# Values of the retention layer turned and stored token-major in the product stage; rotation on GpSimd, norms on ScalarE, one sample-state update per score chunk

## Chip, core and metric

The kernel runs on one core of one Trainium2 chip. The metric is the device time of one launch in microseconds (us), by its median over runs. All operands are float32; a large product is done as three passes over high and low halves (XH·WH + XL·WH + XH·WL), where the halves are made in the kernel from the loaded weights and activations.

## What is computed

Two layers for 512 prompt tokens and 64 sample tokens (8 sequences of 8), together T = 576 columns: differential attention with a paged cache, then retention. The change concerns the second layer and what leads up to it:

```python
proj = h @ w_in                                  # q 2048 | k 2048 | v 4096 | gate 4096 columns
q = rotate(q, pos); k = rotate(k, pos) * RET_K_DIM ** -0.5      # x1*cos - x2*sin, x1*sin + x2*cos
# prompt: 4 chunks of 128 tokens for each of 8 heads (keys 256 wide, values 512 wide)
scores = einsum('bhid,bhjd->bhij', q, k) * decay
o = einsum('bhij,bhje->bhie', scores, v) + einsum('bhid,bhde->bhie', q, s_prev) * decay_q
s_new = g**c * s_prev + einsum('bhjd,bhje->bhde', k_dec, v)
# sample: the same with one chunk of 8 tokens and a loaded state for each of 8 sequences
y = x + rms_norm((o * rsqrt(mean(o*o) + eps) * silu(gate)) @ w_out)
```

The states after the last chunk, for the prompt and for each sample sequence, are outputs as well.

## The kernel before

Activations stand in memory feature-major: 128 partitions of features, tokens along the row. The kernel goes through these stages, all from one Python plan:

- attention, to about 1620 us;
- `norm_between`: the norm between the layers and the first input projections of layer 1 (6 column steps of 32 projection tiles), to about 1790 us. GpSimd recombines the normed activations there in four `x_rec` operations, which VectorE's `x_mix` wait for;
- the products, to about 2672 us: 40 pairs of weight columns (256 columns each) of the input projection of layer 1, each made with 7 products in place of 8 (`Products.product`), whose results ScalarE and VectorE drain into `staged`, a buffer with two places of 256 features by 576 tokens. When the first product of the next pair is issued, the pair is stored to the DRAM tensor `retention_inputs`, feature-major. The weights come in by `load_quads`, are summed (`quad_sum`) and split (`quad_split`) on VectorE and ScalarE two products ahead;
- `layer_one`, to about 3550 us: the retention of the eight heads, interleaved with 656 projection tiles. A tile is six matmuls of 288 columns; the first 128 tiles project the last head's remaining columns, the others are the output projection, whose weights come in chunks of eight tiles: `load_w` (SyncE queue), `split_w` (ScalarE copies the high half to WH, VectorE subtracts it into WL), `project` (TensorE), `evacuate` (VectorE adds the result to `x_rows`);
- a final norm.

The order is written out by hand. The plan is one list of `Stage` objects; each engine runs the stages that have work for it, strictly in the list's order, and waits on semaphores whose counts (`before`, `done`, `after`) follow from the list. In `layer_one` one tile is issued per slot, and `retention_work` gives each stage of a head a slot: head h begins at slot BASE + 64 h, so a head's period is 64 tiles, and its early loads and its late gates lie in the slots of its neighbours. One head's work there is:

- `load_v4`: the values, feature-major, from `retention_inputs`; `natural` with what = "r": TensorE turns them into token-major `rvn` (20 transposes of 128x128 per head, in six groups at slots 0 to 9), with a ScalarE copy out of PSUM behind each group;
- `rope`: the rotation of queries and keys, four VectorE operations for each (L2133 to L2138), slots -12 to -3;
- `rs_keys`, `pad_rows`, `rs_mask`: the sample's scores, eight small DMAs issued by ScalarE (L1722, L1723) that lay its keys and values out in zero-padded rows, and its masks;
- `ret_scores`, `ret_out`, `ret_state`: four prompt chunks, nine slots apart, from slot 15;
- `ret_rstd`, `ret_norm` (L2195, VectorE), `gate` (TensorE transposes, VectorE product, L2216) and `store_ret`: norm, gating and store of the five token tiles, slots 48 to 70;
- `rs_out` (slot 56): the sample's output from its loaded states; `rs_state` (slots 65, 69, 73, 77): four groups of four state updates, each TensorE into PSUM banks 4 to 7 and four VectorE operations out of them (L2203); `store_state` after them. Slots 65 to 77 are slots 1 to 13 of the next head.

TensorE's matmuls are at L1230, its transposes at L1233. `area` is the name of the shared SBUF region in which all of these buffers lie, `low_banks` are the PSUM banks of the projection, `high_banks` the other ones. GpSimd does only small powers (L2319) in this layer.

Of the kernel before, what the change touches and what calls it, by code (L numbers as in the profile page):

```python
# [92 lines left out]
def adds(s):  # L93
# [14 lines left out]
    if k == "evacuate":  # L108
        return {f"proj{a['cb']}_drained": 1, **({f"mixed_out{a['hh']}": 16} if a.get("row") is not None and a["cb"] and a["pieces"][-1][2] == T else {})}
    if k == "load_quads":  # L110
        return {f"quads_in{a['r']}": 16}
# [10 lines left out]
    if k == "rope":  # L122
        return {"rotated": 1} if a["part"] == 2 else {}
# [8 lines left out]
    if k == "store_x":  # L132
# [42 lines left out]
        "ret_rstd": {"o_var": 1, "o_rstd": 1}, "ret_norm": {"o_normed": 1},  # L175
# [3 lines left out]
        "load_v4": {"v4_in": 16}, "load_g4": {"g4_in": 16}, "silu_g": {"g_ready": 1},  # L179
# [33 lines left out]
class Projections:  # L213

    def __init__(self, shift=0):
        self.shift = shift
        self.chunks, self.tiles, self.at, self.drains, self.stores = [], [], 0, {}, {}
# [19 lines left out]
    def load(self, n):  # L237
        return [Stage("load_w", slot=(n + self.shift) % 2, **self.chunks[n])] if n < len(self.chunks) else []

    def tile(self):  # L240
# [5 lines left out]
        if i == 2 and n + 1 < len(self.chunks):  # L246
            out += [Stage("split_w", slot=(n + 1 + self.shift) % 2)] + self.load(n + 3)
# [240 lines left out]
BASE = 8  # L488


class Products:
# [35 lines left out]
    def product(self, m):  # L527
# [8 lines left out]
        if i == 0 and n:  # L536
            out += self.store(n - 1)
# [8 lines left out]
def layer_one_inputs(prods, after):  # L546

    out = []
    for m in range(prods.count):
        out += (prods.split(m + 2) if m else []) + prods.product(m) + after.get(prods.count - m, [])  # L550
# [3 lines left out]
def retention_loads(h, stored):  # L554
    rows = lambda *steps: [(stored, h, s) for s in steps]
    return dict(q=Stage("load_qk", which=0, stored=rows(0)), k=Stage("load_qk", which=1, stored=rows(1)),
                v=Stage("load_v4", stored=rows(2, 3)), g=Stage("load_g4", stored=rows(4, 5)))


def retention_work(h, stored):  # L560
# [6 lines left out]
    if h:  # L567
        put(-40, loads["v"])
        put(-20, loads["q"], loads["k"])
        put(-14, Stage("load_head"))  # L570
        for k in range(8):
            put(22 + 3 * k, Stage("load_state", b=2 * (k % 4) + k // 4))
    for which in range(2):
        for part in range(3):
            put(-12 + (8 if h == 0 else 0) + 5 * which + 2 * part, Stage("rope", which=which, part=part))
# [3 lines left out]
    put(10, loads["g"])  # L579
    put(24, Stage("silu_g"))  # L580
    put(13, Stage("rs_keys"))
    put(14, Stage("pad_rows"))
    put(22, Stage("rs_mask"))
    for c in range(4):
        put(15 + 9 * c, Stage("ret_scores", c=c))
        put(18 + 9 * c, Stage("ret_out", c=c))
        put(19 + 9 * c, Stage("ret_state", c=c))
    put(49, Stage("store_state_p"))
    put(48, Stage("ret_rstd", t=0, n=4))
    for t in range(4):  # L590
        put(51 + t, Stage("ret_norm", t=t))
        put(54 + 3 * t, Stage("gate", t=t))
        put(57 + 3 * t, Stage("store_ret", t=t))
    put(56, Stage("rs_out"))
    put(59, Stage("ret_rstd", t=4, n=1))
    put(63, Stage("ret_norm", t=4))
    put(67, Stage("gate", t=4))
    put(70, Stage("store_ret", t=4))
    for g in range(2):
        for e in range(2):  # L600
            put(65 + 4 * (2 * g + e), Stage("rs_state", g_=g, e=e))
        for j in range(4):
            put(73 + 8 * g + 2 * j, Stage("store_state", b=2 * j + g))
    kt = CH * (h % 2)
    put(96 if h == 0 else 84, Stage("load_x", part=h % 2, kt=kt, row=CH * h, width=T, layer=1))
    for k in range(CH):
        put(105 + 4 * k, Stage("split_x", part=h % 2, kt=kt + k, width=T))
# [6 lines left out]
def layer_one(proj, stored):  # L614

    at = {}
    for h in range(HEADS):
# [5 lines left out]
               norm_last(last))  # L623
    out = []
# [64 lines left out]
def norm_between(proj, prods):  # L689
# [6 lines left out]
    rec = lambda q, buf: [Stage("x_rec", q=q, buf=buf)]  # L696
    at = {3: lambda: n.transpose(2), 4: lambda: n.square(3), 8: lambda: n.scale(3), 12: lambda: n.square(4), 20: lambda: n.transpose(3),
          24: lambda: n.scale(4), 36: lambda: n.transpose(4), 40: lambda: rec((0, 0), 2) + rec((1, 0), 4) + rec((1, 1), 3) + rec((0, 1), 1),
# [1695 lines left out]
```

## Time and profile before

| | us |
|---|---|
| median of 3 runs (3670.4, 3679.14, 3679.67) | 3679.14 |
| the profiled execution | 3678.48 |
| its span, first to last instruction | 3675.8 |
| TensorE busy in the span | 3404.7 (93%) |
| VectorE busy | 2191.4 (60%) |
| ScalarE busy | 1093.5 (30%) |
| GpSimd busy | 100.1 (3%) |

The profile follows one execution. TensorE's busy share is an average over stages with different limits, so the stretches are read apart: in the product stage and in the retention layer. Idle time of TensorE is listed by the engine and the line that it waited for; idle time of another engine costs nothing by itself. The granted clock of TensorE over the span was 0.976 of the full 2.4 GHz, and it is not the same in all stretches.

### The profile page before, as it was taken

The page shows a single profiled execution, that of the slowest core. Times are in us where ns is not written, and L with a number is a line of the kernel's source. Part 1 is how long each engine was busy: PE and PEld are TensorE (multiplying, and loading weights), DVE is VectorE, ACT ScalarE, POOL GpSimd, SP SyncE. Part 2 cuts the span into 40 slices and gives each one's busy share as a digit, 9 for nine tenths or more (in the row PEclk, how much of TensorE's full clock was granted, in tenths as well). Part 3 has the DMA queues.
Part 4 walks back from the last instruction along what each step waited for, and adds up shares of the span by engine and source line. Part 5 has one row for each costly group of instructions (what it writes and reads, how often), then busy time and mean ns, then how long its engine had stood idle before and what let it go on. Part 6 is the DMA issues. An engine that isn't in the chain of part 4 may idle for free.

```text
span 3675.8 us, 65361 instructions
## 1 busy us (share of the span) xinstructions
PE 3404.7 (93%) x25284; PEld 3005.9 (82%) x25284; DVE 2191.4 (60%) x3311; ACT 1093.5 (30%) x1606; POOL 100.1 (3%) x91
## 2 busy tenths in 40 slices
PE   7999999999999998888999999999988888888897
PEld 7988887787788777687999999999976666666687
DVE  4466566656656665265677777677734445555565
ACT  4222222222222322133433333333322322222223
POOL 1000000000000000022000000000000000000000
PEclk9999999999999999999999999999999999999999
DMA  5466888788788877644233333333355545555444
GB/s 179 152 208 214 286 268 266 252 288 268 258 274 284 277 257 246 197 164 159 89 118 118 124 130 124 124 119 118 117 170 199 174 150 176 196 198 191 165 157 144
DMA packets 497126, 698.18 MB, mean 190 GB/s; under 512 B 37041, under 2 KB 295218, under 8 KB 493682
## 3 DMA queue, kind: packets, MB, share of 16 engines
q1 hardware_dynamic: 419010, 593.18, 49.4%
q10 hardware_dynamic: 77392, 100.55, 7.7%
q8 instruction: 201, 3.29, 0.4%
q0 software_dynamic: 416, 0.28, 0.1%
q14 instruction: 107, 0.88, 0.1%
HBM read 593.36 MB, written 98.96 MB: 188 GB/s over the span
## 4 chain that ended last, share of the span: by engine, by line
PE 80%; DVE 10%; issue 4%; DMA 3%; ACT 2%; SPq 1%; DVEq 0%; POOL 0%; ACTq 0%; POOLq 0%
PE low_banks L1230 53%; PE high_banks L1230 25%; PE high_banks L1233 3%; DVE WL L1849 2%; DVE area L2203 2%; DMA area<-in_cache_v 1%; ACT WH L1534 1%; SPq L1135 1%; DVE area L1945 1%; DVE x_rows L1871 1%; DMA WR<-in_w_in_ret 1%; ACT XH L1534 0%; ACT area L1591 0%; DVE area L2134 0%; DVE XL L1854 0%
## 5 line engine op out<-in xcount | busy, mean ns | idle before, releaser
L1230 PE MATMUL low_banks<-XH,WH 128*128 128x288 f32 (+2 forms) x4632 | 1143.3, 314 | 59.2 <-DVE WL L1849 32.1
L1230 PE MATMUL low_banks<-XH,WL 128*128 128x288 f32 (+2 forms) x4632 | 1075.6, 300 | 0.0
L1230 PE MATMUL low_banks<-XL,WH 128*128 128x288 f32 (+2 forms) x4632 | 1074.8, 300 | 0.0
L1230 PEld LDWEIGHTS low_banks<-XH,WH 128*128 128x128 f32 x4632 | 782.6, 193 | 195.6 <-issue 140.1
L1230 PEld LDWEIGHTS low_banks<-XL,WH 128*128 128x128 f32 x4632 | 785.7, 193 | 0.0
L1230 PEld LDWEIGHTS low_banks<-XH,WL 128*128 128x128 f32 x4632 | 785.3, 193 | 0.0
L1230 PE MATMUL high_banks<-area 128*32 128x256 f32 (+9 forms) x4720 | 637.7, 471 | 66.1 <-issue 14.1
L1230 PEld LDWEIGHTS high_banks<-area 128*32 128x32 f32 (+3 forms) x4720 | 273.7, 139 | 292.7 <-issue 212.7
L1849 DVE TENSOR_TENSOR WL<-WR,WH 128x1024 fp32r<-128x1024 f32 x273 | 347.2, 1272 | 272.1 <-ACT WH L1534 266.1
L1534 ACT ACTIVATE WH<-WR 128x1024 fp32r<-128x1024 f32 x273 | 288.2, 1056 | 483.8 <-PE low_banks L1230 401.0
L1945 DVE STREAM_TRANSPOSE area<-area 128x512 f32<-128x512 f32 x512 | 334.9, 691 | 113.2 <-PE high_banks L1230 64.9
L1534 ACT ACTIVATE area<-high_banks 128x512 f32<-128x512 f32 (+2 forms) x224 | 118.5, 535 | 845.9 <-PE high_banks L1233 585.1
L2085 DVE TENSOR_TENSOR WL<-area,WH 128x1024 fp32r<-128x1024 f32 x187 | 229.2, 1225 | 143.6 <-ACT WH L1534 141.4
L1534 ACT ACTIVATE WH<-area 128x1024 fp32r<-128x1024 f32 x188 | 199.9, 1063 | 258.3 <-DVE area L2079 151.1
L1233 PE MATMUL high_banks<-eye_sb,area 128*128 128x128 f32 (+2 forms) x984 | 163.7, 288 | 121.8 <-DVE area L2203 56.1
L1233 PEld LDWEIGHTS high_banks<-eye_sb,area 128*128 128x128 f32 (+2 forms) x984 | 120.8, 146 | 149.0 <-issue 109.8
L2079 DVE TENSOR_TENSOR area<-area 128x1024 f32<-128x1024 f32 x160 | 196.1, 1226 | 21.4 <-DVE third L2085 0.5
L1230 PE MATMUL high_banks<-mixes,WH 128*128 128x288 f32 x864 | 172.6, 294 | 0.0
L1230 PE MATMUL low_banks<-mixes,WH 128*128 128x288 f32 x848 | 169.4, 294 | 0.0
L2085 DVE TENSOR_TENSOR third<-area,third 128x1024 fp32r<-128x1024 f32 x93 | 114.0, 1226 | 88.0 <-ACT third L1534 87.1
L2319 POOL TENSOR_TENSOR area<-area,power 128x1 f32<-128x1 f32 (+4 forms) x67 | 52.8, 789 | 3524.0 <-DVE area L1820 3102.3
L1591 ACT ACTIVATE area<-low_banks 128x288 f32<-128x288 f32 (+2 forms) x192 | 78.9, 411 | 225.1 <-PE low_banks L1230 218.0
(178 smaller groups left out, 3184.4 us busy)
## 6 DMA issues: line engine op xcount, KB each, us to landing
area<-in_cache_k SPq DMA_DIRECT2D x512, 256.0 KB, 4.7
area<-in_cache_v SPq DMA_DIRECT2D x512, 256.0 KB, 5.3
area<-in_w_in_ret SPq DMA_DIRECT2D x161, 512.0 KB, 5.8
WR<-in_w_in_attn SPq DMA_DIRECT2D x136, 512.0 KB, 5.5
out<-area ACTq DMA_DIRECT2D x73, 512.0 KB, 3.9
WR<-in_w_out_ret SPq DMA_DIRECT2D x66, 512.0 KB, 3.9
area<-in_state_ret SPq DMA_DIRECT2D x64, 512.0 KB, 9.5
retention_inputs<-area ACTq DMA_DIRECT2D x48, 576.0 KB, 2.9
```

What stands on the lines that cost most here:

```text
L1135: sp.dma_start(Vr[t:128:GROUP, half * GROUP:(half + 1) * GROUP, :], cv[page, :, pair * 512:(pair + 1) * 512].rearrange("a (o j) n -> j (a ...
L1230: return nc.tensor.matmul(out, a, b, start=start, stop=stop, skip_group_check=True)
L1233: return nc.tensor.matmul(out, a, ident[0:n, 0:n], start=True, stop=True, is_transpose=True, skip_group_check=True)
L1534: return nc.scalar.activation(out, in_, ACT.Copy, scale=scale)
L1591: last = nc.scalar.activation(dst[:, lo:hi], bank[2 * cb + b][:, 0:hi - lo], f)
L1849: v.tensor_tensor(WL[:, slot, :, :], spare_chunk if spare else WR[:, slot, :, :], WH[:, slot, :, :].bitcast(f32), SUB).then_inc(sem["w_lo" ...
L1871: last = v.tensor_tensor(dst[:, lo:hi], bank[2 * cb + b][:, 0:hi - lo], dst[:, lo:hi], ADD)
L1945: v.transpose(KTs[:, :, 128 * (u % 2) + 32 * pp:128 * (u % 2) + 32 * pp + 32], Kr[:, slot, :].rearrange("p (m i) -> p m i", i=32)).then_in ...
L2079: v.tensor_tensor(to, a, b, op).then_inc(sem["quad_sums"], 1)
L2085: v.tensor_tensor(lo, quad(r, what), hi.bitcast(f32), SUB).then_inc(sem["w_lo"], 1)
L2203: v.scalar_tensor_tensor(out=mine, in0=mine, scalar=decay8[:, g:g + 1], in1=bank[4 + j][:, :], op0=MUL, op1=ADD).then_inc(sem[f"drained{4 ...
L2319: nc.gpsimd.tensor_tensor(out, a, power[0:R, 0:n], ALU.pow).then_inc(sem[name], 1)
```

## The change

1. **Values.** After product 0, 1 and 2 of the next pair, a pair that holds value columns is turned on TensorE straight from `staged` (`turn_v`, PSUM banks 6 and 7), copied by ScalarE into `vstage` and, after product 3, stored by two DMAs of ScalarE's queue (`store_v`) into a new DRAM tensor `retention_values`, token-major; its feature-major store goes away. That is 12 pairs of heads 1 to 6, and one of head 0, whose other pair is turned among the last projection tiles of `norm_between`. Head 7's are turned in the first slots of `layer_one`. In the retention, `load_rvn` loads `rvn` as it is needed, and the six `natural` groups per head with their ScalarE copies are gone.
2. **Rotation.** `rope` is five GpSimd operations for each of queries and keys (3 of 576 elements per partition become 4, with one of 1152), at slots -13 and -12.
3. **Norm.** `ret_norm` is a ScalarE copy with a scale (`o_scaled`), at the slots it had.
4. **Sample.** `rs_out` moves from slot 56 to 21, each `rs_state` group to five slots behind a chunk's `ret_state` (24, 33, 42, 50). The even `store_state` go to 37 to 43, the odd ones to 55 to 61, the loads of the next states to -12 to -3 and 4 to 13. The gates come in the order 4, 0, 1, 2, 3 (slots 55, 58, 61, 64, 67).
5. **Small moves.** `rs_keys` 13 to 9, `pad_rows` 14 to 10, `rs_mask` 22 to 17, `silu_g` 24 to 22, the gate's load 10 to 8, BASE 8 to 16 (`load_x` and `split_x` earlier in turn). In `norm_between` the four `x_rec` move from tile 40 to tile 104, each `x_mix` waits for its own. Two of the first three weight chunks of `layer_one` get spare buffers, so that they load during the products. SBUF is laid out anew for all of this.

```diff
 class Products:
...
+        if n and self.pairs[n - 1][2] is not None:
+            h, hh = self.pairs[n - 1][2]
+            if i < 3:
+                out.append(Stage("turn_v", j=i, o=1 - n % 2))
+            if i == 3:
+                self.stores[mixed_row(h, 2 + hh)] = Stage("store_v", h=h, hh=hh)
+                out.append(self.stores[mixed_row(h, 2 + hh)])
+        elif i == 0 and n:
             out += self.store(n - 1)
...
 def retention_work(h, stored):
...
+        put(-13 + which, Stage("rope", which=which))
...
-    for hh in range(2):
-        for j in range(3):
-            put(5 * hh + 2 * j, Stage("natural", what="r", hh=hh, j=j))
...
+        put(24 + 9 * c - (c == 3), Stage("rs_state", g_=c // 2, e=c % 2))
...
+            def turn_v(g, j, o):
+                for d in ("proj0_drained", "proj1_drained", "half_act", "half_dve"):
+                    pe.wait_ge(sem[d], c.before(d))
+                n = 6 + j % 2
+                free(n)
+                for t, R in TILES[2 * j:2 * j + 2]:
+                    for cb in range(2):
+                        at = (t % 2) * 256 + cb * 128
+                        last = tr(bank[n][0:R, at:at + 128], staged[:, 2 * o + cb, t * 128:t * 128 + R])
                 last.then_inc(sem[f"full{n}"], 1)
...
+            def store_v(g, h, hh):
+                for n in ("drained6", "drained7"):
+                    act.wait_ge(sem[n], c.before(n))
+                cols = slice(512 * h + 256 * hh, 512 * h + 256 * hh + 256)
+                act.dma_start(values_d[0:SEQ, cols].rearrange("(t p) n -> p t n", p=128), vstage[:, 0:4, :]).then_inc(sem["vn_out"], 16)
+                act.dma_start(values_d[SEQ:T, cols], vstage[0:SMP, 4, :]).then_inc(sem["vn_out"], 16)
...
+            def ret_norm(g, t):
+                act.wait_ge(sem["o_rstd"], c.before("o_rstd"))
+                copy(oN[:, t, :], oN[:, t, :], scale=rst[:, 5 + t:6 + t]).then_inc(sem["o_scaled"], 1)
...
+            def rope_(g, which):
+                mine = (rqT, rkT)[which]
...
+                tt = nc.gpsimd.tensor_tensor
+                o.link(tt(rt[:, 0, :], mine[:, 1, :], sin[:, 0, :], MUL))
+                o.link(tt(rt[:, 1, :], mine[:, 0, :], sin[:, 0, :], MUL))
+                o.link(tt(mine[:], mine[:], cos.broadcast_to([128, 2, T]), MUL))
+                o.link(tt(mine[:, 0, :], mine[:, 0, :], rt[:, 0, :], SUB))
+                tt(mine[:, 1, :], mine[:, 1, :], rt[:, 1, :], ADD).then_inc(sem["rotated"], 1)
```

**TensorE among the products.** Before, one product's matmuls (`third` is a split weight, XL and XH the activations) run into the next one's (`mixes`, WH) with nothing between:

```order
L1230 MATMUL low_banks<-XL,third 128x288
L1230 MATMUL low_banks<-XH,third 128x288 x2
L1230 MATMUL low_banks<-XL,third 128x288
L1230 MATMUL low_banks<-XH,third 128x288
L1230 MATMUL high_banks<-mixes,WH 128x288 [waits mix_lo,half_dve,w_lo]
L1230 MATMUL high_banks<-mixes,WH 128x288
```

At the same kind of place in the changed kernel, where the pair before holds values:

```order
L1255 MATMUL low_banks<-XL,third 128x288
L1255 MATMUL low_banks<-XH,third 128x288
L1258 MATMUL high_banks<-eye_sb,area 128x128 [waits half_dve,half_act,drained6,proj1_drained,proj0_drained]
L1258 MATMUL high_banks<-eye_sb,area 128x128 x3
L1255 MATMUL high_banks<-mixes,WH 128x288 [waits mix_lo,half_dve,w_lo]
L1255 MATMUL high_banks<-mixes,WH 128x288
```

Four transposes with a wait for `half_act` and `half_dve`, the drains' counts, stand now between two products.

**TensorE around a sample-state update.** Before (in a head's first slots), the update's four matmuls (`128x512`) stand among transposes of the next head's values, which wait for the same banks (`drained7`):

```order
L1233 MATMUL high_banks<-eye_sb,area 128x128 [waits drained7,v4_in]
L1233 MATMUL high_banks<-eye_sb,area 128x128 x3
L1230 MATMUL low_banks<-XH,WH 128x288 [waits proj0_drained,x_lo,w_lo]
L1230 MATMUL low_banks<-XH,WH 128x288
L1230 MATMUL low_banks<-XL,WH 128x288 x2
L1230 MATMUL low_banks<-XH,WL 128x288 x2
L1230 MATMUL high_banks<-area 128x512 [waits drained6,drained5,drained7,drained4,kz_ready]
L1230 MATMUL high_banks<-area 128x512 x3
L1230 MATMUL low_banks<-XH,WH 128x288 x2
L1230 MATMUL low_banks<-XL,WH 128x288 x2
L1230 MATMUL low_banks<-XH,WL 128x288 x2
L1233 MATMUL high_banks<-eye_sb,area 128x128 [waits drained7,v4_in]
```

Now it stands right behind a chunk's scores (the `128x128` rows; the two transposes turn that chunk's keys) and three tiles ahead of `ret_out`:

```order
L1255 MATMUL high_banks<-area 128x128 [waits drained4]
L1255 MATMUL high_banks<-area 128x128
L1258 MATMUL high_banks<-eye_sb,area 128x128 [waits drained5]
L1258 MATMUL high_banks<-eye_sb,area 128x128
L1255 MATMUL low_banks<-XH,WH 128x288 x2
L1255 MATMUL low_banks<-XL,WH 128x288 x2
L1255 MATMUL low_banks<-XH,WL 128x288 x2
L1255 MATMUL high_banks<-area 128x512 [waits drained6,drained5,drained7,drained4,kz_ready]
L1255 MATMUL high_banks<-area 128x512 x3
...
L1255 MATMUL high_banks<-area 128x512 [waits rvn_in,qd_ready,drained6,drained5,drained4]
```

No transposes of values follow the update any more; the scores ahead of it and the output behind it use its banks instead.

**ScalarE around `pad_rows`.** Before, the eight small DMAs stand behind the copy of the sample's keys (`64x256`), and the next operation is the copy of a chunk's keys (`128x256`):

```order
L1534 ACTIVATE area<-high_banks 64x256 [waits padded_in,full5]
L1722 DMA area<-area 16x256 [waits full6,full5,full7,full4,drained7,kz_ready,drained5]
L1723 DMA area<-area 16x512
...
L1723 DMA area<-area 16x512
L1753 DMA out<-area 128x2x512 [waits drained6,drained7,drained5,drained4]
L1534 ACTIVATE area<-high_banks,area 128x256 [waits full5]
```

Now:

```order
L1568 ACTIVATE area<-high_banks 64x256 [waits padded_in,full5,w_used]
L1770 DMA area<-area 16x256 [waits full6,full5,full7,full4,rvn_in,kz_ready,drained5]
L1771 DMA area<-area 16x512
...
L1771 DMA area<-area 16x512
L1568 ACTIVATE WH<-WR 128x1024 [waits w_used,w_in1]
L1568 ACTIVATE area<-high_banks,area 128x256 [waits full5,proj0_full,w_hi]
```

A weight chunk's high half (`WH<-WR`) now stands right behind the eight DMAs.

## Rows read from the trace of the kernel before

**Rows 1.** Windows: stretch, its length, busy us of PE, PEld, DVE, ACT, POOL, clock, DMA
```profile
1800.00:2660.00 860.00, 860.00 (x6503) 860.00 (x6502) 609.82 (x619) 316.87 (x348) 0.00 (x0) 1.00 0.36 121
2763.20:3519.10 755.90, 635.74 (x3893) 510.05 (x3893) 394.84 (x618) 187.55 (x315) 20.92 (x14) 0.94 0.53 180
```
**Rows 2.** Waits of PE from 2763.2 to 3519.1: total us, times, longest
```profile
PE high_banks L1233 <- DVE area L2203: 55.6, 27, 3.3
PE high_banks L1233 <- DVE area L2195: 21.1, 7, 3.6
PE high_banks L1233 <- DVE area L2216: 14.9, 7, 2.4
...
PE high_banks L1230 <- DVE area L2157: 7.7, 7, 1.1
```
**Rows 3.** Timeline of PE, 3085 to 3121: start, busy, operation, idle before
```profile
3093.49 0.60 PE L1233 MATMUL high_banks<-eye_sb,area 128*128 128x128 f32 x4
3093.84 0.51 PE L1230 MATMUL low_banks<-XH,WH 128*128 128x288 f32 x2
...
3105.68 1.02 PE L1233 MATMUL high_banks<-eye_sb,area 128*128 128x128 f32 x4 [1.98 <-DVE area L2203]
3106.35 0.83 PE L1230 MATMUL low_banks<-XH,WH 128*128 128x288 f32 x2
...
3109.77 0.38 PE L1233 MATMUL high_banks<-eye_sb,area 128*64 128x128 f32 x2
3109.91 0.50 PE L1230 MATMUL low_banks<-XH,WH 128*128 128x288 f32 x2
```
**Rows 4.** Timeline of ACT, 3118 to 3150 (ACTq: DMAs issued by ScalarE)
```profile
3133.95 0.54 ACTq L1722 DMA_DIRECT2D area<-area  x1
...
3138.36 0.61 ACTq L1723 DMA_DIRECT2D area<-area  x1
...
3141.99 0.60 ACT L1731 ACTIVATE area<-high_banks 128x512 f32<-128x512 f32 x1
...
3142.57 1.05 ACT L1534 ACTIVATE WH<-WR 128x1024 fp32r<-128x1024 f32 x1
...
3147.84 2.13 ACT L1634 ACTIVATE area<-area 128x2304 f32<-128x2304 f32 x1 [4.22 <-PE low_banks L1230]
```
**Rows 5.** Chain that ended last, around 2730: five projection tiles in a row
```profile
2729.72 3.98 PE low_banks L1230 x30
```
**Rows 6.** Groups of DVE by line and shape, 2763.2 to 3519.1: busy, mean ns
```profile
L1849 DVE TENSOR_TENSOR WL<-WR,WH 128x1024 fp32r<-128x1024 f32 x56 | 68.6, 1226 | 116.6 <-ACT WH L1534 116.3
...
L2138 DVE TENSOR_TENSOR area<-area 128x1152 f32<-128x1152 f32 x14 | 19.0, 1357 | 0.4
...
L2195 DVE TENSOR_SCALAR area<-area 128x512 f32<-128x512 f32 x35 | 16.3, 482 | 0.5
L2134 DVE TENSOR_TENSOR area<-area 128x576 f32<-128x576 f32 x13 | 9.9, 758 | 0.4
```
**Rows 7.** Timelines of POOL at 1655 and of all engines at 1672 to 1676
```profile
1660.98 0.54 POOL L2319 TENSOR_TENSOR area<-area,power 64x1 f32<-64x1 f32 x1 [5.35 <-DVE area L1820]
...
1672.97 5.13 POOL L2365 TENSOR_TENSOR area<-XH,XL 128x2304 f32<-128x2304 f32 x1 [11.46 <-DVE XL L2286]
...
1674.46 4.73 DVE L1849 TENSOR_TENSOR WL<-WR,WH 128x1024 fp32r<-128x1024 f32 x1 [1.56 <-ACT WH L1534]
```
**Rows 8.** DMA issues from 2976 to 3085: KB each, median us to landing
```profile
out<-area ACTq DMA_DIRECT2D x9, 512.0 KB, 3.9
...
area<-in_state_ret SPq DMA_DIRECT2D x8, 512.0 KB, 10.3
```
**Rows 9.** Timeline of all engines at 2656, where one product begins and the last one drains
```profile
2656.24 3.34 PE L1230 MATMUL high_banks<-mixes,third 128*128 128x288 f32 x24
...
2656.66 0.46 DVE L2096 TENSOR_TENSOR area<-high_banks,area 128x288 f32<-128x288 f32 x1
```
**Rows 10.** Waits of all engines from 1668 to 1725: total us, times, longest
```profile
PE low_banks L1230 <- DVE WL L1849: 14.6, 6, 5.2
```

More of the change, by code:

```diff
@@ L122, in adds @@
     if k == "rope":
[L123 removed]
+        return {"rotated": 1}
     if k == "load_x_tile":
@@ L237, in load @@
     def load(self, n):
-        return [Stage("load_w", slot=(n + self.shift) % 2, **self.chunks[n])] if n < len(self.chunks) else []
+        return [Stage("load_w", slot=(n + self.shift) % 2, spare=self.spares.get(n), **self.chunks[n])] if n < len(self.chunks) else []
     def tile(self):
@@ L246, in tile @@
         if i == 2 and n + 1 < len(self.chunks):
-            out += [Stage("split_w", slot=(n + 1 + self.shift) % 2)] + self.load(n + 3)
+            out += [Stage("split_w", slot=(n + 1 + self.shift) % 2, spare=self.spares.get(n + 1))] + self.load(n + 3)
         for cb, kinds in after:
@@ L576, in retention_work @@
-    for hh in range(2):
-        for j in range(3):
-            put(5 * hh + 2 * j, Stage("natural", what="r", hh=hh, j=j))
[L579 to L583, printed above, removed]
+        put(-13 + which, Stage("rope", which=which))
+    put(8, loads["g"])
+    put(22, Stage("silu_g"))
+    put(9, Stage("rs_keys"))
+    put(10, Stage("pad_rows"))
+    put(17, Stage("rs_mask"))
+    put(21, Stage("rs_out"))
@@ L623, in layer_one @@
                norm_last(last))
+    for hh in range(2):
+        at = merge(at, turn_values(proj.stores, HEADS - 1, hh, hh, [32 * hh + t for t in (36, 39, 42, 46)]))
     out = []
@@ L707, in norm_between @@
     at.update({158: lambda: prods.sum(0, "s1"), 166: lambda: prods.sum(0, "s3"), 185: lambda: prods.split(0), 190: lambda: prods.split(2)})
+    turns = turn_values(proj.stores, 0, 0, 0, (164, 167, 170, 174))
     for t in range(6 * 32):
-        out += at[t]() if t in at else []
+        out += (at[t]() if t in at else []) + turns.get(t, [])
         out += proj.tile()
     out += prods.split(1)
+    late = turn_values(proj.stores, 0, 1, 1, (0, 1, 2, 3))
+    prods.late_turn = [late[m][0] for m in range(4)]
     return out
@@ L812, in plan @@
     stored = Stored(proj, prods, last)
-    begun = last.load(0), last.load(1)
-    begun[0][0].a["spare"] = begun[1][0].a["behind_products"] = True
-    opening = {9: [Stage("load_rope")], 4: begun[0], 2: begun[1]}
+    last.spares = {0: 0, 1: 1}
+    begun = [last.load(n) for n in range(3)]
+    begun[1][0].a["behind_products"] = begun[2][0].a["behind_products"] = True
+    opening = {9: [Stage("load_rope")], 4: begun[0] + begun[1], 2: begun[2]}
     inputs = layer_one_inputs(prods, opening)
@@ L820, in plan @@
     at = inputs.index(prods.mm[prods.count - 1])
[L821 to L822 removed]
+    inputs[at:at] = [Stage("split_w", slot=1, spare=0)]
+    inputs += [Stage("relay_area"), Stage("pads")] + [Stage("load_state", b=2 * (k % 4) + k // 4) for k in range(8)]
     segs += [Segment(inputs), Segment(layer_one(last, stored))]
```

207 lines of the change are left out of this document (103 added, 104 removed).

## The prediction, made before the changed kernel ran

> **What bounds the kernel now.** I read the stretches first [rows 1]. In the product stage TensorE is busy for all of its 860 us at clock 1.00, so anything added to it there is paid in full. In the retention layer, over the 755.9 us from the sample's output of head 0 to that of head 7, which is seven head periods of 108.0 us, it is busy for 635.7 us: 120.2 us idle, 17.2 us per head. The mean clock there is 0.94. Clock has two levels, 2.4 and 1.2 GHz, so a mean of 0.94 stands for 0.06 x 755.9 = 45 us lost, or 0.38 us for each idle us. That the loss hangs on the idle time is seen in one row pair: behind a wait of 1.98 us a tile's first pair of matmuls took 0.83 us, against 0.51 us elsewhere [rows 3]. I therefore price an idle us in this layer at 1.38 us.
>
> Next, what the idle time waits for [rows 2]. The state updates' way out of PSUM (L2203) holds up transposes for 55.6 us, the product with the gate (L2216) for 14.9 us; most of these transposes are the next head's values, which need the same banks. The gates' transposes wait 21.1 us for the norms (L2195), the sample's scores 7.7 us for the keys (L2157). These four make 99 of the 120 us; all of them lie between a head's slot 51 and the next one's slot 13. VectorE is only 52% busy over the stretch: it is late in that place, not full.
>
> **The change part by part.** The sum is made against the profiled execution, 3678.48 us, which is 0.7 us below the median of the three runs; the measurement of this kernel can tell about 0.3% (11 us) from no change.
>
> *Transposes of values.* A group of four takes 93.84 - 93.49 = 0.35 us of TensorE's time, one of two 0.14 us [rows 3]. A head has four of the one and two of the other, 1.7 us, and they leave the retention: 8 x 1.7 = 13.4 us at least. They come back in the products (below).
>
> *Waits removed.* With no transposes behind the state updates, the 55.6 + 14.9 us go, and the norms and the rotation leave VectorE: two operations of 1.36 and two of 0.75 us for each of queries and keys, and five of 0.48 us per head [rows 6], 10.8 us. The old cause is gone; I now ask what is late next, stage by stage in the new order. A tile is 3.98 / 5 = 0.80 us [rows 5].
>
> (a) ScalarE issues the eight DMAs of `pad_rows` at slot 10 in 5.0 us (133.95 to 138.97) [rows 4]. Behind them now stands the copy of a weight chunk (1.05 us) [rows 4], then VectorE's subtraction (1.23 us) [rows 6]; TensorE needs the chunk six tiles on, 4.8 us. With 0.8 us for hand-overs the chain takes 8.1 us: 3.3 us late, per head.
> (b) The state update at slot 24 waits for the copy of the chunk's keys, which stands behind `silu_g`, 2.13 us on ScalarE [rows 4], against two tiles and the scores: 1.2 us.
> (c) The first gate (slot 55) waits for ScalarE's norms, 0.60 us each by an operation of the same size [rows 4], behind a weight copy and a state store: 1.8 us, where the old norms cost 21.1 / 7 = 3.0 us.
> (d) `rs_keys` waits for the rotation. GpSimd's `x_rec` took 5.13 us for 2304 elements, 2.2 ns each, and its smallest operation 0.54 us [rows 7]. The rotation has 2 x 3456 elements in ten operations: 15.4 us, at most 15.4 + 10 x 0.54 = 20.8 us. From slot -13 to slot 9 there are 22 tiles, five gates' transposes and a few us of idle time, some 21 us. It just fits; the old wait was 1.1 us per head, I take 0.5, between 0 and 5.
> (e) Banks between a state update and the next `ret_out`: four drains of about 0.75 us against the update and three tiles, 0.7 us in all.
> (f) The second gate's product on VectorE needs a buffer whose store was queued on ScalarE's ring behind two state stores of 512 KB, 3.9 us each to landing [rows 8]: 1.0 us, between 0 and 5.
>
> Sum: 8.5 us per head where 17.2 stood. A head gains 8.7 x 1.38 + 1.7 = 13.7 us, seven heads 96 us; with head 0's transposes outside the stretch, 98 us.
>
> GpSimd and VectorE get into each other's way: while `x_rec` ran, the subtraction of a weight chunk, 1.23 us otherwise [rows 6], took 4.73 us [rows 7]. An operation of the rotation has a half or a quarter of `x_rec`'s elements, so it can hold such a subtraction up by 2.6 us at most, and the chunk's way through ScalarE and VectorE (2.6 us with hand-overs) has 4.8 us before it is needed. I take 0, at worst 3 x 0.4 us per head.
>
> The Trainium skill speaks against this part: "SBUF — State Buffer", section "Who interferes with whom", says the two engines take a shared port pair as an exclusive lock, the second one blocking until the first has finished; the 4.73 us agree. "GPSIMD Engine Reference", section 3.1, has an elementwise add on GpSimd at 1.96 times VectorE's time; by that ratio and VectorE's rows the rotation would take 16.5 us per head, and the sum would stay as it is.
>
> *Turned values in the products.* TensorE has no gap there, so all of it is paid. Three groups cost 0.35 + 0.35 + 0.14 = 0.84 us. Two of them (behind products 0 and 1) wait for drains of the product that has just ended; product 2 has no drain of its own. In the row pair the next product begins at 2656.24 and the last drain ends at 2656.66 + 0.46: 0.88 us that so far other matmuls cover [rows 9]. A pair then costs 2 x 0.88 + 0.84 = 2.6 us, and there are 13 (heads 1 to 6, and one of head 0): 34 us. Ends: 13 x 0.84 = 11 us if the drains are always done; if VectorE has just begun a sum of 1.23 us each time, 13 x (2 x 2.11 + 0.84) = 66 us. I take the row. ScalarE's copies and the two stores fill a queue that is busy for 37% of the time [rows 1] and that nobody waits for at once: nothing. Head 0's other pair and head 7's two are turned among projection tiles, three groups each at 0.84 us: 2.5 us.
>
> *`x_rec` moved.* Between 1668 and 1725 TensorE waits 14.6 us for weight chunks [rows 10]; a locked subtraction is 4.73 - 1.23 = 3.5 us late [rows 6, 7], and some two or three of these fall there, the rest of the wait being chunks that come late beside the quads' loads. At tile 104 the lock comes again, but away from those loads: -2 us, between -8 and +6. The two spare weight chunks help a transition whose wait is on the last store: 0, between -6 and +6.
>
> Sum: 3678.5 - 98 + 34 + 2.5 - 2 = 3615 us.
>
> **The rivals.**
>
> *A, the forecast*, half of the waits go, products pay 34 us: 3590 to 3645.
>
> *B, the new waits are hidden.* My (a) to (f) are read from an order by hand, and a wait in one place shortens the next. If only 3.5 us per head remain, the retention gives 7 x (13.7 x 1.38 + 1.7) = 144 us: 3678.5 - 146 + 34 = 3567 us. For it: no place of the new order holds five groups that want the same banks. Against: (a) is plain arithmetic.
>
> *C, most is eaten.* With 12.5 us per head still idle (a late state load of the sample, which needed 10.3 us to land [rows 8] and now has to be there 35 slots earlier in a head; a late store at (f)), the retention gives 7 x (4.7 x 1.38 + 1.7) = 57 us: 3678.5 - 59 + 36 = 3655 us. Products at their upper end come to the same, 3615 + 32 = 3647 us.
>
> *D, slower: the rotation becomes the bound.* `rs_keys` and all of a head's scores stand behind it, and TensorE cannot go round. If GpSimd's small operations with the lock take twice `x_rec`'s rate, 15.4 x 2 = 31 us against 21, every head waits 10 us more: 8 x 10 x 1.38 = 110 us, 3725 us. The change turns slower from about 6 us extra per head (8 x 6 x 1.38 = 66 us), that is, when the rotation takes 27 us or longer. Against: `x_rec`'s 2.2 ns per element held also while VectorE was working.
>
> *E, nothing to be told*, within 11 us of before: C with a little more on either side.
>
> The skill's ratio, weighed above, would give D only if it were twice as large; no rival of its own follows from it.
>
> **How the numbers follow.** A 0.55, B 0.17, C 0.16, D 0.07, E 0.05. The likeliest is A, 3615 us. The range goes from 3555 (B with a little less idle time) to 3665 us (C, and the products' upper end): out of it fall D, most of E and a small part of B. Faster by over 0.3%: A, B and most of C, 0.86. Within 0.3%: E and the rest of C, 0.07. Slower: 0.07.
>
> **What would show it.** In the profile of the changed kernel: the product stage some 35 us longer, with TensorE's waits for VectorE and ScalarE at the new transposes, about 26 of them at 0.9 us. Head periods of 94 us in place of 108, with 8 to 9 us idle each and a clock of about 0.97; a wait of about 3 us for the weight subtraction once per head (a); waits of the gates below 2 us (c). GpSimd busy for 15 to 21 us per head, done before `rs_keys`. It would be wrong if TensorE waits long for GpSimd or for `state_in`, if the waits at the products are over 1.5 us each, or if the weight subtraction beside the rotation takes longer than the chunk's slack.

## The result

| | before | changed |
|---|---|---|
| median of 7 runs, us | 3679.14 | 3657.83 |
| ratio, 95% interval | 1 | 0.9939 (0.9925 to 0.9952) |
| profiled span, us | 3675.8 | 3655.8 |
| clock granted over the span | 0.976 | 0.978 |

The change makes the kernel 0.6% faster, 21 us by the medians. The forecast was 64 us, 3615 us: the sign was right, the time lies inside the range given, and the size was missed by a factor of three. The twenty microseconds of the span are the sum of four stretches. Up to the first product the changed kernel is 3.5 us later (1783.0 before, 1786.5 now). The products take 39.6 us more. The seven head periods, from the sample's output of head 0 to that of head 7, take 60 us less. What lies around these periods is 3 us shorter. So the retention gave 60 us where 96 were expected, and the products took 39.6 where 34 were expected.

The windows show both. First the products of the kernel before, then the products and the seven periods of the changed one (columns as in [rows 1]):

```profile
1783.00:2672.10 889.10, 889.10 (x6720) 889.05 (x6720) 624.92 (x636) 326.93 (x359) 0.00 (x0) 1.00 0.36 122
```
```profile
1786.50:2715.20 928.70, 908.68 (x6850) 902.76 (x6850) 624.98 (x635) 343.47 (x397) 0.00 (x0) 1.00 0.35 117
2764.50:3460.50 696.00, 608.98 (x3768) 485.19 (x3768) 321.78 (x511) 190.65 (x312) 133.61 (x84) 0.95 0.60 199
```

A head's period is 99.4 us, against 108.0. TensorE is idle for 87 us of the 696, 12.4 us per head, where the prediction had 8.5 and the kernel before 17.2 [rows 1]. VectorE lost 73 us of work and GpSimd gained 113 us, as intended.

What TensorE waits for in these periods is no longer what it was [rows 2]. The state updates, 55.6 us before, are down to 0.5 us, so that part of the change did what it should. The gates' way out (L2248, the former L2216) rose from 14.9 to 27.3 us, and a new wait stands at the top, for VectorE's additions to `x_rows` (L1921):

```profile
PE low_banks L1255 <- DVE x_rows L1921: 30.5, 19, 3.5
PE high_banks L1258 <- DVE area L2248: 27.3, 7, 7.0
PE high_banks L1258 <- ACT area L1568: 11.8, 7, 2.5
PE high_banks L1255 <- issue: 6.5, 9, 1.1
...
PE high_banks L1255 <- DVE area L2210: 3.5, 6, 2.0
...
PE high_banks L1258 <- DVE area L2235: 0.5, 1, 0.5
```

Both of the first two lead to VectorE, which is busy for less than half of the stretch. So the next view is what VectorE itself waits for there. In the kernel before, its largest wait was 116 us for ScalarE's weight copies and its list of waits had no row for a DMA. Now the first row is one:

```profile
DVE area L2248 <- DMA gated_retention<-area: 109.7, 15, 10.3
DVE WL L1899 <- ACT WH L1568: 69.2, 23, 7.0
```

The product of a gate (L2248) writes into one of two buffers and waits until the store of that buffer's last tile has landed. The DMA view shows why this costs something now. KB each and median us from issue to landing of the gated stores, seven periods before, then after:

```profile
gated_retention<-area ACTq DMA_DIRECT2D x28, 256.0 KB, 2.3
gated_retention<-area ACTq DMA_DIRECT2D x7, 128.0 KB, 2.0
```
```profile
gated_retention<-area ACTq DMA_DIRECT2D x28, 256.0 KB, 7.2
gated_retention<-area ACTq DMA_DIRECT2D x7, 128.0 KB, 8.8
```

One head's gates in the timeline of TensorE, and the two VectorE operations behind them:

```profile
3117.25 0.66 PE L1258 MATMUL high_banks<-eye_sb,area 128*128 128x128 f32 x4 [1.67 <-ACT area L1568]
...
3129.67 0.63 PE L1258 MATMUL high_banks<-eye_sb,area 128*128 128x128 f32 x4 [3.30 <-DVE area L2248]
3131.78 0.82 PE L1255 MATMUL low_banks<-XH,WH 128*128 128x288 f32 x2 [1.49 <-DVE x_rows L1921]
...
3143.12 0.51 PE L1255 MATMUL low_banks<-XH,WH 128*128 128x288 f32 x2 [1.79 <-DVE x_rows L1921]
...
3154.41 0.51 PE L1255 MATMUL low_banks<-XH,WH 128*128 128x288 f32 x2 [1.80 <-DVE x_rows L1921]
```
```profile
3128.83 0.69 DVE L2248 TENSOR_TENSOR area<-high_banks,area 128x512 f32<-128x512 f32 x1 [8.78 <-DMA gated_retention<-area]
...
3139.57 0.69 DVE L2248 TENSOR_TENSOR area<-high_banks,area 128x512 f32<-128x512 f32 x1 [6.34 <-DMA gated_retention<-area]
```

The gate of token tile 0 waits 8.78 us for the store of the sample's tile; meanwhile TensorE stops at the gate of tile 2, whose PSUM bank is not free (3.30 us), and then at a projection whose result VectorE could not yet take away (1.49 us). The gate of tile 2 then waits 6.34 us for the store of tile 0, and TensorE loses another 1.79 us. These 6.6 us are item (f) of the prediction, priced there at 1.0 us with an upper end of 5. Over the seven periods it is the 27.3 us at the gates and some 18 of the 30.5 us for `x_rows`, about 6.5 us per head; the rest of the `x_rows` row is mainly item (a). The 1.80 us at 3154.41 is item (a), the chunk behind `pad_rows`, priced at 3.3 (VectorE waits there for the chunk's high half and takes the projection's result away late); the 1.67 us at 3117.25 is item (c), priced at 1.8.

How full the DMA engines are while gates are stored is in the last columns of the windows, the DMA share and GB/s. Two steps of 5 us with gated stores under way in the kernel before, then two in the changed one:

```profile
3090.00:3095.00 5.00, 5.00 (x41) 5.00 (x41) 3.50 (x6) 2.35 (x4) 0.00 (x0) 1.00 0.37 108
3095.00:3100.00 5.00, 2.71 (x22) 2.47 (x20) 4.86 (x7) 0.00 (x0) 1.59 (x1) 1.00 0.53 159
```
```profile
3120.00:3125.00 5.00, 5.00 (x41) 5.00 (x40) 0.06 (x1) 1.06 (x1) 4.76 (x4) 1.00 0.96 278
3130.00:3135.00 5.00, 3.51 (x16) 3.30 (x15) 3.08 (x6) 1.06 (x1) 0.00 (x0) 0.54 0.85 241
```

The products wait as foreseen, 26 times, 20.0 us in all. Half of the waits are put down to VectorE's drain (L2146). The other half, which the view calls "issue", stands at the first group, where ScalarE drains (in one pair the group begins at 2323.01 us, and ScalarE's drain ends at 2322.80):

```profile
PE high_banks L1258 <- DVE area L2146: 10.5, 13, 0.8
PE high_banks L1258 <- issue: 9.5, 13, 1.0
```

### The profile page after: what moved, and what is told of

It reads as the page before. It is cut to its first block, busy times and chain, and to the rows that moved or that the text cites. A ratio compares the mean times of both kernels' runs of the same rounds, so it can differ in the third digit from the quotient of the medians.

```text
span 3655.8 us, 65423 instructions
## 1 busy us (share of the span) xinstructions
PE 3402.1 (93%) x25284; PEld 3000.8 (82%) x25284; DVE 2118.9 (58%) x3207; ACT 1117.4 (31%) x1646; POOL 232.5 (6%) x171
## 4 chain that ended last, share of the span: by engine, by line
PE 76%; DVE 8%; DMA 6%; issue 4%; ACT 3%; ACTq 2%; SPq 1%; POOL 1%; DVEq 0%; POOLq 0%
PE low_banks L1255 49%; PE high_banks L1255 24%; DMA gated_retention<-area 3%; PE high_banks L1258 2%; DVE WL L1899 2%; DMA area<-in_cache_v 1%; ACT WH L1568 1%; SPq L1159 1%; DVE x_rows L1921 1%; DVE area L1995 1%; ACT area L1568 1%; ACTq L1771 0%; ACTq L1770 0%; ACTq L1803 0%; ACT XH L1568 0%
## 5 line engine op out<-in xcount | busy, mean ns | idle before, releaser
L1255 PE MATMUL high_banks<-area 128*32 128x256 f32 (+8 forms) x4720 | 631.3, 467 | 44.9 <-DMA area<-in_cache_v 13.6
L1255 PEld LDWEIGHTS high_banks<-area 128*32 128x32 f32 (+2 forms) x4720 | 274.0, 139 | 260.6 <-issue 190.0
L1899 DVE TENSOR_TENSOR WL<-WR,WH 128x1024 fp32r<-128x1024 f32 x272 | 357.8, 1315 | 219.6 <-ACT WH L1568 214.1
L1258 PE MATMUL high_banks<-eye_sb,area 128*128 128x128 f32 (+2 forms) x984 | 161.1, 285 | 88.5 <-DVE area L2248 27.3
L2351 POOL TENSOR_TENSOR area<-area,power 128x1 f32<-128x1 f32 (+3 forms) x67 | 43.2, 646 | 2333.5 <-DVE area L1870 1915.4
```

The lines of the kernel that those rows point to most:

```text
L1255: return nc.tensor.matmul(out, a, b, start=start, stop=stop, skip_group_check=True)
L1258: return nc.tensor.matmul(out, a, ident[0:n, 0:n], start=True, stop=True, is_transpose=True, skip_group_check=True)
L1899: v.tensor_tensor(WL[:, slot, :, :], WR[:, slot, :, :] if spare is None else spare_chunk[spare], WH[:, slot, :, :].bitcast(f32), SUB).then ...
L2351: nc.gpsimd.tensor_tensor(out, a, power[0:R, 0:n], ALU.pow).then_inc(sem[name], 1)
```

## The experiments

Each is the changed kernel with one edit, unless said otherwise. The gains below are differences of ratios to the kernel before (0.9939 for the changed one), times its 3680 us. A ratio's interval is about 6 us to either side, so a gain is known to about 8 us.

### One wait in the products

```diff
-                out.append(Stage("turn_v", j=i, o=1 - n % 2))
+                out.append(Stage("turn_v", j=i, o=1 - n % 2, made=self.drains[n - 1, 6]))
...
-                for d in ("proj0_drained", "proj1_drained", "half_act", "half_dve"):
+                for d in ("proj0_drained", "proj1_drained"):
                     pe.wait_ge(sem[d], c.before(d))
+                if made:
+                    for d in ("half_act", "half_dve"):
+                        pe.wait_ge(sem[d], c.after(made, d))
```

> The changed kernel (3657.8 us) with one wait altered: a turn of values in the products waits for the last drain of its own pair, which ended a product earlier, and no longer for the drain that was just issued. Theory (the wait is what costs): 26 waits of 0.71 and 0.81 us plus the restart of the matmul pipeline behind them go, about 24 us, to 3634 us, and a turned pair costs 0.84 us. Rival (breaking the stream of products costs, whatever is waited for): under 8 us gained, 3650 us or more.

Ratio 0.9868 (0.9851 to 0.9884): 26 us gained. TensorE is busy for the whole product stage again:

```profile
1792.00:2695.80 903.80, 903.80 (x6850) 903.24 (x6850) 624.87 (x635) 343.05 (x397) 0.00 (x0) 1.00 0.36 120
```

The stage is 25 us shorter than in the changed kernel (928.7) and 14.7 us longer than before (889.1), which is 1.13 us for each of the 13 turned pairs. So the turning itself is cheap, and the wait was the cost: it was for the drain of the product just issued, which writes the other half of `staged`.

### Whose traffic holds up the gated stores

Four kernels. The first issues the stores of the sample's states from SyncE's queue:

```diff
-                act.dma_start(st_out[g + b * HEADS], Sin[:, b, :].rearrange("p (e v) -> p e v", e=2)).then_inc(sem[f"state_out{b}"], 16)
+                sp.dma_start(st_out[g + b * HEADS], Sin[:, b, :].rearrange("p (e v) -> p e v", e=2)).then_inc(sem[f"state_out{b}"], 16)
```

> The changed kernel with the stores of the sample's states issued by SyncE instead of ScalarE, at the same slots. Theory (the gated stores stand behind 512 KB state stores in ScalarE's DMA queue): the gated stores land in about 2.3 us as before the change, VectorE's 110 us of waiting for them go, TensorE's 6.6 us per head at the gates shrink to about 1, 45 to 50 us gained, 3610 us. Rival (the DMA engines are full in this stretch, the queue does not matter): the gated stores still take 7 us, under 10 us gained. A third: SyncE's loads come late behind the stores' waits, no gain or a loss with TensorE waiting for the weights.

Ratio 0.9912 (0.9897 to 0.9927): 10 us gained, hardly more than the noise. The gated stores land no sooner, and VectorE still waits 90.5 us for them:

```profile
out<-area SPq DMA_DIRECT2D x56, 512.0 KB, 5.1
...
gated_retention<-area ACTq DMA_DIRECT2D x28, 256.0 KB, 7.3
...
gated_retention<-area ACTq DMA_DIRECT2D x7, 128.0 KB, 8.4
```

My first theory, that the stores stand in line behind the state stores of their own queue, falls. The Trainium skill could have told: "DMA: Bandwidth & Descriptors", section "Queues, rings and completion order", says that the queues of SyncE and ScalarE use the same 16 DMA engines, which take packets from them in turn; the 7.3 us agree.

The second moves the loads of the next states behind the gates:

```diff
-            put((-12, 4)[k // 4] + 3 * (k % 4), Stage("load_state", b=2 * (k % 4) + k // 4))
+            put((-1, 7)[k // 4] + 2 * (k % 4), Stage("load_state", b=2 * (k % 4) + k // 4))
```

> The changed kernel with the loads of the next head's sample states at slots -1 to 5 and 7 to 13 (were -12 to -3 and 4 to 13), so that they no longer run while the gates' results are stored. The queue theory has fallen: with the state stores on another queue the gated stores still took 7.3 us. Theory now (the DMA engines are shared with 512 KB loads and stores at that time): the gated stores land in 2.5 to 4 us, VectorE's 110 us of waiting for them fall below 40, 25 to 45 us gained, less up to 2 us per head for the sample's output waiting for its states: 3615 to 3635 us. Rival (the gated stores are slow by themselves or by the state stores): they still take 6 us or more, under 10 us gained.

Ratio 0.9877 (0.9859 to 0.9895): 23 us gained, just under the theory's 25 to 45, and the theory's reason is borne out only in part. The first store, of the sample's tile, lands in 3.8 us instead of 8.8. The others still take 7.0 us, and VectorE's wait falls to 72.4 us, not below 40: the state stores still run beside them, and at the later gates so do the loads that were moved.

```profile
gated_retention<-area ACTq DMA_DIRECT2D x28, 256.0 KB, 7.0
gated_retention<-area ACTq DMA_DIRECT2D x7, 128.0 KB, 3.8
```
```profile
DVE area L2248 <- DMA gated_retention<-area: 72.4, 18, 7.5
```

The third leaves the stores of the sample's states out:

```diff
-        put(37 + 2 * j, Stage("store_state", b=2 * j))
-        put(55 + 2 * j, Stage("store_state", b=2 * j + 1))
...
-                sp.wait_ge(sem[f"state_out{b}"], c.before(f"state_out{b}"))
+                for n in range(4, 8):
+                    sp.wait_ge(sem[f"drained{n}"], c.before(f"drained{n}"))
```

> The changed kernel without the stores of the sample's states (that output is not written). With the state loads moved away the 256 KB gated stores still took 7.0 us, the 128 KB one 3.8 us. Theory (loads and state stores both share the DMA engines with them): now 3 to 5 us, 25 to 45 us gained. Rival (their own small pieces make them slow, whatever runs beside): still 6 us or more, under 10 us gained.

Ratio 0.9832 (0.9814 to 0.9850): 39 us gained, with the loads where they were.

```profile
gated_retention<-area ACTq DMA_DIRECT2D x28, 256.0 KB, 4.8
...
gated_retention<-area ACTq DMA_DIRECT2D x7, 128.0 KB, 5.9
```

So both kinds of transfer slow the gated stores. For the state stores it is shown by all of them: 7.2 us with, 4.8 without. For the loads it is shown by the sample's store alone, 8.8 us with and 3.8 without. In the kernel before it was 2.3 us, and there neither ran at that time: one head's last state load was issued ahead of the gated stores and its state stores behind them.

```profile
3067.29 0.62 SPq L1202 DMA_DIRECT2D area<-in_state_ret  x1
```
```profile
3091.39 0.37 ACTq L1758 DMA_DIRECT2D gated_retention<-area  x1
...
3115.73 0.37 ACTq L1758 DMA_DIRECT2D gated_retention<-area  x1
3120.03 0.39 ACTq L1753 DMA_DIRECT2D out<-area  x1
```

That they meet in the DMA engines fits the DMA shares above (0.96 and 0.85, against 0.37 and 0.53) and the first of the four kernels, where another queue changed nothing; no run separates the engines from the memory behind them.

The fourth leaves the traffic as it is and takes away the reason to wait: a gated tile is written over the normed tile that it was made from, five places instead of two.

```diff
-                for m in ("g_ready", f"gt_out{t % 2}"):
-                    dve.wait_ge(sem[m], c.before(m))
+                dve.wait_ge(sem["g_ready"], c.before("g_ready"))
...
-                to = gt[:, t % 2, :].rearrange("p (k t) -> p k t", k=4)[:, :, 0:R]
+                to = oN[:, t, :].rearrange("p (k t) -> p k t", k=4)[:, :, 0:R]
...
             def square(c_):
+                for m in ("gt_out0", "gt_out1"):
+                    act.wait_ge(sem[m], c.before(m))
```

> The changed kernel with each gated tile written over the normed tile it was made from, five places in all, instead of into one of two buffers; no gate then waits for a store. Theory (the two buffers make the stores' slow landing count): VectorE's wait for the stores is zero, TensorE's 6.6 us per head at the gates fall to about 1, 40 to 50 us gained, 3612 us, though the stores land as late as before. Rival (the slow stores show up elsewhere, at the load of the gated rows or the weights): under 15 us gained.

Ratio 0.9788 (0.9768 to 0.9808): 56 us gained, more than expected, and a period of 91.5 us. The stores land later than ever, and neither VectorE nor TensorE waits for them:

```profile
PE low_banks L1255 <- DVE x_rows L1923: 17.9, 9, 4.7
...
PE high_banks L1258 <- DVE area L2249: 0.9, 1, 0.9
```
```profile
gated_retention<-area ACTq DMA_DIRECT2D x28, 256.0 KB, 13.4
gated_retention<-area ACTq DMA_DIRECT2D x7, 128.0 KB, 10.1
```

### The sample's gate earlier

```diff
-    put(55, Stage("gate", t=4))
-    put(58, Stage("store_ret", t=4))
+    put(39, Stage("gate", t=4))
+    put(42, Stage("store_ret", t=4))
```

> The changed kernel with the sample's gate at slot 39 (was 55) and its store at 42 (was 58). Theory (queue): the wait of 3.3 us at the gate of token tile 0 goes, but that tile's own store still stands behind the state stores of slots 55 to 61, so a wait of about 3 us appears at the gate of tile 2: 10 to 25 us gained. Rival (the order of the gates alone was the fault): all 6.6 us per head go, 45 us gained or more.

Ratio 0.9820 (0.9802 to 0.9837): 44 us gained, the rival's number, though not quite by the rival's reason. TensorE's wait at the gates is gone (L2248 has 1.0 us left of 27.3), and so is the first gate's wait for ScalarE's norms, item (c), 11.8 us: part of the gain is (c)'s and not (f)'s. But eight of VectorE's waits for a store remain, 49.0 us:

```profile
PE low_banks L1255 <- DVE x_rows L1921: 39.4, 15, 4.2
...
PE high_banks L1258 <- DVE area L2248: 1.0, 1, 1.0
```
```profile
DVE area L2248 <- DMA gated_retention<-area: 49.0, 8, 11.2
```

The gate of tile 2 still waits for the store of tile 0, and TensorE pays for part of that at the projections. A head's period is 94.3 us, what the prediction had for the whole change.

### The small DMAs one slot later

```diff
-    put(10, Stage("pad_rows"))
+    put(11, Stage("pad_rows"))
```

> The changed kernel with the eight small DMAs one slot later (11, was 10), so that ScalarE copies the weight chunk ahead of them. Theory: TensorE's wait of 1.8 to 3.5 us per head for the chunk goes, 20 to 24 us gained, 3635 us. Rival (ScalarE's copy of the first chunk's keys is now late behind the DMAs and TensorE waits for it): under 5 us gained.

Ratio 0.9891 (0.9873 to 0.9908): 18 us gained, slightly under the theory. TensorE's waits for `x_rows` fall from 30.5 to 17.0 us. Some of it comes back as waits elsewhere: 10.4 us put down to issue, where the changed kernel had 6.5.

```profile
PE low_banks L1255 <- DVE x_rows L1921: 17.0, 13, 2.3
...
PE high_banks L1255 <- issue: 10.4, 11, 1.8
```

### Rotation and norms back on VectorE

The rotation's four operations on VectorE again, at the old slots (-12 to -3), in place of GpSimd's five:

```diff
-        put(-13 + which, Stage("rope", which=which))
+        for part in range(3):
+            put(-12 + 5 * which + 2 * part, Stage("rope", which=which, part=part))
```

> The changed kernel with the rotation back on VectorE, at slots -12 to -3 as before, all else as changed. Theory (VectorE's time beside the gates is idle there anyway, it waits for DMAs; the rotation's move is worth little): within 10 us of 3657.8 us. Rival (the move is a main part of the gain): 8.4 us of VectorE per head are back among the gates, 30 us slower or more, 3690 us.

Ratio 0.9920 (0.9901 to 0.9939): 7 us faster than the changed kernel by the middle, and the intervals overlap. The theory holds: VectorE's 50 us more work fill the time in which it waited for stores (59.5 us of that wait are left of 109.7). The move of the rotation to GpSimd gained nothing that can be measured.

```profile
DVE area L2264 <- DMA gated_retention<-area: 59.5, 15, 6.3
```

The norms, as VectorE operations at the slots that they have:

```diff
-                copy(oN[:, t, :], oN[:, t, :], scale=rst[:, 5 + t:6 + t]).then_inc(sem["o_scaled"], 1)
+                v.tensor_scalar(oN[:, t, :], oN[:, t, :], rst[:, 5 + t:6 + t], None, MUL).then_inc(sem["o_scaled"], 1)
```

> The changed kernel with the norms back on VectorE at their slots. Theory: ScalarE's norms behind a weight copy made the first gate wait 1.7 us, VectorE's stand behind a state update's way out and take 5 x 0.48 us: within 8 us of 3657.8 us. Rival (VectorE is the short one there, the norms' move was worth the 3.0 us per head that they cost before): 25 us slower or more.

Ratio 0.9958 (0.9943 to 0.9974): 7 us slower by the middle, within the theory's 8, and again the intervals overlap. The number held, but not for the theory's reason. The first gate now waits much longer, 53.7 us in seven times, where 11.8 stood; the sample's store has then more time to land, and VectorE waits only 56.7 us for stores. One wait stands for another. What the norms' move is worth once the waits for stores are gone was not run.

```profile
PE high_banks L1258 <- DVE area L2227: 53.7, 7, 8.4
```

### The edits together

Turn's own wait, early gate and later small DMAs:

> The changed kernel with three of the single edits together: the turn waits for its own pair, the sample's gate at slot 39, the small DMAs at slot 11. Singly they were worth 26, 44 and 18 us by the ratios to the kernel before. If they are independent: 86 us below the changed kernel, some 3570 us, with a head's period of about 91.5 us. If the second and third share a wait: 3580 to 3590 us.

Ratio 0.9723 (0.9705 to 0.9741): 80 us gained, 3579.4 us, a period of 92.0 us. That is between the two expectations, 3570 and 3580 to 3590 us; with some 8 us of noise it does not tell them apart.

The same with the gated tiles in place:

> The version with three edits (3579.4 us) and the gated tiles in place. There 48 us of VectorE's waits for stores were left, behind them part of TensorE's 36 us of waits for results to be added. Theory: some 20 us more, 3560 us, a head's period of 89.5 us. Rival (what is left waits for ScalarE): within 6 us of 3579 us.

Ratio 0.9678 (0.9658 to 0.9698), 3557.3 us, a period of 89.4 us: 17 us gained on the version with three edits by the ratios, where some 20 were expected. Over seven periods TensorE is idle for 34 us, 4.8 us per head:

```profile
2740.90:3366.70 625.80, 592.15 (x3769) 468.64 (x3769) 330.03 (x511) 189.05 (x312) 142.67 (x84) 0.98 0.65 221
```

And that with the rotation on VectorE:

> As the version with four edits, but the rotation back on VectorE. Alone on the changed kernel that was 7 us faster, where VectorE had idle time at the gates. Theory (with that idle time gone VectorE's 8.4 us per head count): 10 to 30 us slower than the version with the rotation on GpSimd. Rival (VectorE is still not short there, and the lock is avoided): equal or faster.

Ratio 0.9673 (0.9655 to 0.9690), 3553.9 us: no difference to the one before. My theory fell: even without idle time at the gates VectorE has room for the rotation. The two versions are 3.2 and 3.3% below the kernel before, 2.6 and 2.7% below the changed one.

## Why the prediction was right or wrong

**Right: where the time lies.** The products pay for the turned values and the retention gains. The price of idle time held as well: a mean clock of 0.95 over 696 us is 34.8 us lost for 87 us idle, 0.40 us each where 0.38 was taken. With 4.8 us of idle time less per head, the prediction's own formula gives 7 x (4.8 x 1.38 + 1.7) = 58 us, and 60 were measured.

**Right: most of the new waits.** (c) came out at 11.8 / 7 = 1.7 us against 1.8. (a) was 1.8 us in the head shown, 1.4 to 3.5 over the heads, against 3.3; its removal was worth 18 us, 1.9 us per head at 1.38 us for an idle us over seven heads. (b) and (e) together were about 1.1 us (0.8 and 0.3 in most heads) against 1.9. (d) cost nothing: GpSimd rotates in 18.3 us, inside the 15.4 to 20.8 that the rates of [rows 7] gave, and begins as soon as the norm's small power is done, so that it ends at 3129.3, 15 us before VectorE takes the keys at 3144.0.

```profile
3110.99 1.42 POOL L2406 TENSOR_TENSOR area<-area 128x576 f32<-128x576 f32 x1
...
3127.86 1.40 POOL L2410 TENSOR_TENSOR area<-area 128x576 f32<-128x576 f32 x1
```

The rival D, a rotation that becomes the bound, is thereby excluded. The lock that the prediction reckoned with was seen (a weight subtraction of 3.12 us beside one of the wider operations, against 1.23) and cost TensorE nothing to speak of, 0.19 us in the head shown.

**Wrong: item (f).** This step failed: "The second gate's product on VectorE needs a buffer whose store was queued on ScalarE's ring behind two state stores [...]: 1.0 us, between 0 and 5." It was about 6.5 us per head, 6.6 in the head shown. Three things were off. The store was priced by a queue's order, from the 3.9 us of one state store; the queue's order was not the cause (another queue, 7.3 us), and transfers of both queues that run at the same time were. The wait was counted once, but it comes at two gates: tile 0 waits for the sample's store and tile 2 for tile 0's. The second does not hang on the first, since it stayed when the first was gone (49.0 us in eight times with the sample's gate early). And the price was taken low in its interval without a row that spoke for it: in the kernel of [rows 8] the gated stores, the state stores and the state loads came one after the other. Its removal alone (gates in place) gave 56 us, more than the 36 us by which the retention fell short. With (f) at 1.0 us and the other items as measured, 6.9 us of idle time per head would be left against the forecast's 8.5. So the missing 43 us of the sum are this term first, then 6 us in the products.

**A size that was off: the products.** 39.6 us against 34. Of these, 24.9 us went when the turn waited for its own pair only: 20.0 us of waiting in 26 waits, and 4.9 us in which TensorE had been busy longer. That is 0.96 us for each wait, where one row pair [rows 9] had given 0.88; the transposes took 1.13 us per pair in the stage without waits, against 0.84 counted from the retention.

**Wrong in mechanism, small in size: `x_rec`.** The prediction let the move from tile 40 to tile 104 shift the lock in time, for -2 us. GpSimd has no tiles in its list; it starts when its inputs are there, at 1675.4 against 1673.0 before [rows 7]:

```profile
1675.38 23.33 POOL L2397 TENSOR_TENSOR area<-XH,XL 128x2304 f32<-128x2304 f32 x4 [13.60 <-DVE XL L2318]
```

TensorE's waits for weight chunks from 1600 us to the first product are 17.5 us, 17.8 before. A place in the list moves an operation in time only if its engine has something ahead of it there. The stretch ends 3.5 us later, of which the turning of head 0's other pair was priced at 0.84 (the 2.5 us of the sum are for it and head 7's two); the rest was not taken apart.

**The rivals.** C named the right place, "a late store at (f)", and its 12.5 us of idle time per head are what was measured, 12.4. Its total, 3655 us, is 3 us from the result. The 12.5 us were set and not worked out from rows, and a late state load was named beside the late store, so that nearness is in part luck. It had a chance of 0.16, and should have had more: a change that draws the state loads, the state stores and the gated stores into the same 15 slots had a row of its own to be asked for, the DMA share of these slots before and the bytes that each stage adds there.

## What to carry to other kernels

When stages move, add up the bytes that their transfers bring into each stretch, not only the engines' operations: a store that landed in 2.3 us in a quiet place took 7 us in a busy one, and what makes that count is a buffer that is used again too soon. Look for a place that is dead already (here the tile that was just read) before moving traffic about. And a wait in an inserted step should name the work that it needs, not the last work in the list: 26 us hung on that in an otherwise cheap step.

## What the runs showed of the hardware

A 256 KB store lands in 7.2 to 7.3 us (median) when 512 KB loads and stores run beside it, whether those stores are issued on its own queue or on the other; without the sample's state stores in 4.8, and in 2.3 in the kernel before, where of these only weight loads ran beside it. With no engine of the computation waiting for them, the stores took 13.4 us in the median, and that kernel was the fastest with a single edit.
